# Head norms of the dilated attention and of the output: sums in four column tiles, inverse on 128 columns, spread through memory

**Profile.** One profiled execution on the slowest core, in us unless ns is written; L12 is line 12 of the kernel. 1 busy time (PEld: TensorE's weight loads), 2 busy tenths in 40 slices (PEclk: granted clock), 3 DMA queues, 4 the chain that ended last, 5 costly groups with the idle time before them and its releaser, 6 DMA issues.

```text
span 1672.0 us, 27269 instructions
## 1 busy us (share of the span) xinstructions
PE 1637.4 (98%) x10821; PEld 1299.4 (78%) x10821; DVE 994.8 (59%) x1740; ACT 669.5 (40%) x1175; POOL 61.5 (4%) x52
## 2 busy tenths in 40 slices
PE   9989999999899999999999999999999999999998
PEld 7869999988699999878899989997454454545444
DVE  7987777669888776488667697766212212121222
ACT  2264444322654443566453577633222222322222
POOL 0100000001000000015100000000000000000000
PEclk9999999999999999999999999999999999999999
DMA  7314666743146667433312433437999999999996
GB/s 288 126 51 152 243 236 227 281 181 125 70 148 247 243 248 292 181 112 121 115 63 92 150 126 127 168 137 292 369 423 421 423 421 423 421 423 421 422 421 256
DMA packets 64157, 404.82 MB, mean 242 GB/s; under 512 B 12992, under 2 KB 14656, under 8 KB 15424
## 3 DMA queue, kind: packets, MB, share of 16 engines
q1 hardware_dynamic: 63488, 401.86, 62.0%
q10 hardware_dynamic: 576, 1.65, 0.3%
HBM read 402.04 MB, written 1.44 MB: 241 GB/s over the span
## 4 chain that ended last, share of the span: by engine, by line
PE 87%; DVE 7%; ACT 4%; issue 1%; DMA 0%; SPq 0%; DVEq 0%; ACTq 0%
PE ps L863 25%; PE ps L1476 21%; PE ps L1005 10%; PE ps L685 7%; PE ps L1451 4%; PE ps L1467 4%; DVE inv L2532 2%; PE ps L1343 1%; PE ps L1375 1%; DVE wlo L2711 1%; DVE big L2593 1%; PE ps L695 1%; PE ps L1415 1%; PE ps L1354 1%; ACT wb L1873 1%
## 5 line engine op out<-in xcount | busy, mean ns | idle before, releaser
L2330 DVE TENSOR_TENSOR wlo<-ring,whi 128x2048 fp32r<-128x2048 f32 x76 | 174.2, 2292 | 59.8 <-ACT whi L1665 59.2
L863 PE MATMUL ps<-hg_hi,wlo 128*128 128x272 f32 (+1 forms) x672 | 191.4, 285 | 0.0
L863 PE MATMUL ps<-hg_hi,whi 128*128 128x272 f32 (+1 forms) x672 | 191.0, 284 | 0.0
L863 PE MATMUL ps<-hn_lo,whi 128*128 128x272 f32 (+1 forms) x672 | 190.8, 284 | 0.0
L1476 PE MATMUL ps<-big 128*64 128x512 f32 x816 | 181.8, 594 | 0.8 <-ACT big L2154 0.8
L1476 PE MATMUL ps<-ring,big 128*64 128x512 f32 x816 | 181.7, 594 | 0.6 <-ACT big L2170 0.6
L1665 ACT ACTIVATE whi<-ring 128x2048 fp32r<-128x2048 f32 x76 | 145.0, 1908 | 74.8 <-PE ps L863 63.1
L1476 PEld LDWEIGHTS ps<-ring,big 128*64 128x64 f32 x816 | 57.3, 137 | 107.7 <-issue 107.3
L1476 PEld LDWEIGHTS ps<-big 128*64 128x64 f32 x816 | 57.5, 137 | 107.4 <-issue 106.6
L2999 DVE SCALAR_TENSOR_TENSOR big<-big,ps 128x256 f32<-128x256 f32 x34 | 16.3, 481 | 203.5 <-ACT big L2166 203.5
L685 PE MATMUL ps<-hn,ring 128*128 128x272 f32 x576 | 136.0, 393 | 0.0
(11 more groups left out here) (464 smaller groups left out, 3549.4 us busy)
## 6 DMA issues: line engine op xcount, KB each, us to landing
ring<-in_stream SPq DMA_DIRECT2D x277, 1024.0 KB, 5.2
big<-in_stream SPq DMA_DIRECT2D x102, 1024.0 KB, 12.1
h<-in_xT SPq DMA_DIRECT2D x1, 1088.0 KB, 5.2
out_xT<-h SPq DMA_DIRECT2D x4, 256.0 KB, 2.4
big<-in_consts ACTq DMA_DIRECT2D x1, 896.0 KB, 4.7
cst<-in_consts SPq DMA_DIRECT2D x1, 576.0 KB, 6.3
cs<-in_c_rows SPq DMA_DIRECT2D x1, 512.0 KB, 19.0
big<-in_consts ACTq DMA_DIRECT2D x1, 326.5 KB, 3.9
```

The costliest lines, as they stand in the source:

```text
L863: m = mm(out, a[:, at_:at_ + P], b[:, kept], start=first and i == 0, stop=last and i == 2)
L2330: v.tensor_tensor(wlo[j][:, :], ring[:, j, :], whi[d % 3][:, :], ALU.subtract).then_inc(wlo_ready, 1)
```

**Old kernel.**

- time, median of 3 runs: 1673.55 us (1673.4 to 1673.68)
- the profiled execution's own time, span: 1673.84 us, 1672.0 us
- TensorE (PE) busy: 1637.4 us, 98%
- VectorE (DVE) busy: 994.8 us, 59%
- ScalarE (ACT) busy: 669.5 us, 40%
- chain that ended last: PE 87%, DVE 7%, ACT 4%
- PE and DVE busy, 930 to 1015 us: 83.42 and 64.42 of 85 us
- PE and DVE busy, 1015 to 1070 us: 52.61 and 49.17 of 55 us

**Computes.**

```python
def _rms(t, g):
    t32 = t.astype(jnp.float32)
    return t32 * lax.rsqrt(jnp.mean(t32 * t32, axis=-1, keepdims=True) + EPS) * g.astype(jnp.float32)

# gated_deltanet, behind the recurrence
    zg = jax.nn.silu(z.astype(f32).reshape(B, S, GDN_HEADS, GDN_DV))
    o = _rms(o, norm_g) * zg
# dilated_mixture
    q = _rms(q.reshape(B, S, DIL_HEADS, DIL_HD), q_norm_g)
    k = _rms(k.reshape(B, S, DIL_HEADS, DIL_HD), k_norm_g)
```

**Modification.** For the 16 norms that are not of the convolution, TensorE sums four groups of 128 columns into four groups of 32 partitions of one bank (`tile_position`), so that root and reciprocal work on 128 columns instead of 512. The SyncE queue stores one partition of each group to device memory, 4 x 128 numbers, and loads them back as one row of 512 broadcast to all 128 partitions; VectorE then multiplies. The reciprocal (`inverse`) and the product (`dil_norm`, `y_norm`) are now two places in VectorE's program. The store and load of a norm stand in the SyncE queue behind the refill of the slot that `NORM_AFTER` names; the refills are written out instead of partly looped. A few semaphores are merged, and one memset moves from VectorE to GpSimd.

```diff
+NORM_AFTER = dict(K0="K2", K1="K3", K2="Z0", K3="Q0", Q0="Z1", Q1="Q2", Q2="Z2", Q3="V0", dq0="dq0", dq1="dq2", dq2="dk0",
+                  dk0="dk1", dk1="dk2", dk2="dv0", eq0="eq1", eq1="eq2", eq2="ek0", ek0="ek1", ek1="ek2", ek2="ev0",
+                  y0="ev1", y1="G1", y2="G3", y3="G4")
...
+        norm_rows = nc.dram_tensor("norm_rows", (len(SUMS), 4 * P), F32, kind="Internal").ap()
...
-        root2 = root[:, :, :].rearrange("p a b -> p (a b)")[:, 0:1024].rearrange("p (a b) -> p a b", a=2)
+        wide2 = root[:, :, :].rearrange("p a b -> p (a b)")[:, 0:1024].rearrange("p (a b) -> p a b", a=2)
+        root2, quick2 = (root[:, :, :].rearrange("p a b -> p (a b)")[:, o:o + 256].rearrange("p (a b) -> p a b", a=2) for o in (0, 256))
...
+            def rows_spread(name):
+
+                j = SUMS.index(name)
+                sp.wait_ge(inverse_ready, j + 1 - len(TURNED))
+                sp.dma_start(norm_rows[j].rearrange("(i c) -> i c", i=4), quick2[0:P:32, j % 2, :]).then_inc(rows_out, 16)
+                sp.wait_ge(rows_out, 16 * (j + 1 - len(TURNED)))
+                if j >= 2:
+                    sp.wait_ge(mnorm, j - 1)
+                sp.dma_start(inv2[:, j % 2, :], norm_rows[j:j + 1].to_broadcast([P, 4 * P])).then_inc(rows_in, 16)
+
+            for i in range(RING, RB0):
                 refill(i, i % RING)
...
+                for name in SUMS[len(TURNED):]:
+                    if i == B2 + PLACE[NORM_AFTER[name]] + RING:
+                        rows_spread(name)
...
-                mm(ps[:, sum_bank(j), :], ones, src, start=True, stop=True).then_inc(msum, 1)
+                if name in CONV:
+                    mm(ps[:, sum_bank(j), :], ones, src, start=True, stop=True).then_inc(msum, 1)
+                    return
+                for i in range(4):
+                    m = mm(ps[32 * i:32 * i + 32, sum_bank(j), 0:P], ones[:, 0:32], src[:, i * P:(i + 1) * P], start=True, stop=True,
+                           tile_position=(0, 32 * i))
+                m.then_inc(msum, 1)
...
-                f(root2[:, j % 2, :], ps[:, sum_bank(j), :], ACT.Sqrt, bias=e2, scale=1.0 if name in CONV else 1.0 / P)\
+                to, src = (wide2[:, j % 2, :], ps[:, sum_bank(j), :]) if name in CONV else (root2[:, j % 2, :], ps[:, sum_bank(j), 0:P])
+                if j == len(TURNED):
+                    act.wait_ge(mnorm, j)
+                f(to, src, ACT.Sqrt, bias=e2, scale=1.0 if name in CONV else 1.0 / P)\
                     .then_inc(mroot, 1)
...
+            def inverse(name):
+
+                j = SUMS.index(name)
+                dve.wait_ge(mroot, j + 1)
+                v.reciprocal(quick2[:, j % 2, :], root2[:, j % 2, :]).then_inc(inverse_ready, 1)
+
             def head_norm(name, dst, gain):
                 j = SUMS.index(name)
-                dve.wait_ge(mroot, j + 1)
-                link(v.reciprocal(inv2[:, j % 2, :], root2[:, j % 2, :]))
+                if name in CONV:
+                    dve.wait_ge(mroot, j + 1)
+                    link(v.reciprocal(inv2[:, j % 2, :], wide2[:, j % 2, :]))
+                else:
+                    dve.wait_ge(rows_in, 16 * (j + 1 - len(TURNED)))
                 d = dst.rearrange("p a b -> p (a b)")
                 v.scalar_tensor_tensor(d, d, gain, inv2[:, j % 2, :], ALU.mult, ALU.mult).then_inc(mnorm, 1)
...
             low_of("dk2")
-            dil_norm("dq2")
+            dil_norm("dq1")
+            inverse("dq2")
             value_rest(2)
             low_of("dv0")
-            dil_norm("dk0")
+            dil_norm("dq2")
+            inverse("dk0")
             next_state(2)
             low_of("dv1")
-            dil_norm("dk1")
+            dil_norm("dk0")
+            inverse("dk1")
             value_rest(3)
             low_of("dv2")
+            dil_norm("dk1")
+            inverse("dk2")
+            low_of("eq0")
+            low_of("eq1")
             dil_norm("dk2")
...
             dil_weights(2)
+            inverse("ek0")
+            low_of("ev1")
             dil_norm("ek0")
-            low_of("ev1")
-            dil_norm("ek1")
+            inverse("ek1")
             dil_mask(3)
             low_of("ev2")
+            dil_norm("ek1")
...
             low_of("G7")
             dil_weights(7)
+            inverse("y3")
+            low_of("UG0")
             y_norm(3)
-            low_of("UG0")
```

More of the change, by code:

```diff
@@ L78 @@
 TURNS2 = "K0 K1 K2 K3 V0 V1 V2 V3".split()
+TURNED = "K0 K1 K2 K3 Q0 Q1 Q2 Q3".split()
 SUMS = "K0 K1 K2 K3 Q0 Q1 Q2 Q3 dq0 dq1 dq2 dk0 dk1 dk2 eq0 eq1 eq2 ek0 ek1 ek2 y0 y1 y2 y3".split()
@@ L338, in build @@
         zeroed = sem("zeroed")
-        keep_ready = sem("keep_ready")
-        masks_rounded = sem("masks_rounded")
+        const_ready = sem("const_ready")
         h_added = sem("h_added", 16)
@@ L412, in build @@
         gate_a = sem("gate_a")
-        gate_v1 = sem("gate_v1")
-        gdiag_ready = sem("gdiag_ready")
+        gates_step = sem("gates_step")
         gb_full = sem("gb_full")
@@ L431, in build @@
         vn_zeroed = sem("vn_zeroed")
-        gtot_ready = sem("gtot_ready")
         u_full = sem("u_full")
@@ L445, in build @@
         small_moved = sem("small_moved")
-        d_cols = sem("d_cols")
         ya_ready = sem("ya_ready")
@@ L476, in build @@
         acc_full = sem("acc_full")
+        inverse_ready = sem("inverse_ready")
+        rows_out = sem("rows_out")
+        rows_in = sem("rows_in")
         block = ctx.enter_context(nc.Block())
@@ L552, in inverses_back @@
                         sp.dma_start(to[r, :, r], from_blocks[r, i].rearrange("q r c -> r q c")).then_inc(small_moved, 16)
-            T1 = (B2 + ORDER.index("V0")) // RING + 3
-            for i in range(RING, T1 * RING):
+            def rows_spread(name):
[7 more added lines that the diff above has]
+            for i in range(RING, RB0):
                 refill(i, i % RING)
@@ L654, in keep_busy @@
                     mm(ps[:, bank, :].rearrange("p (a b) -> p a b", a=4), keep, keep4, start=True, stop=True)
-            pe.wait_ge(keep_ready, 1)
+            pe.wait_ge(const_ready, 1)
             keep_busy(6, 17)
@@ L716, in scores @@
                         W(pe, "q_zeroed", 2, l)
-                        pe.wait_ge(masks_rounded, 3)
+                        pe.wait_ge(const_ready, 4)
                     W(pe, "qk_ready", 3 * head + 3, l)
@@ L1094, in decay_rows @@
             def decay_rows():
-                pe.wait_ge(gdiag_ready, 1)
+                pe.wait_ge(gates_step, 2)
                 for o, src in enumerate((gt_[:, 5, :], gt_[:, 0, :])):
@@ L1825, in keys_scaled @@
                 act.wait_ge(x_out, 4)
-                act.wait_ge(gtot_ready, 1)
+                act.wait_ge(gates_step, 4)
                 act.wait_ge(qk_full, 4)
@@ L1936, in _ @@
             conv_act("K3")
-            act.wait_ge(gate_v1, 1)
+            act.wait_ge(gates_step, 1)
             f(gt_[0:GH, 2, :], gt_[0:GH, 1, :], ACT.Ln).then_inc(gate_a, 1)
@@ L1964, in _ @@
             f(MB[:, :, :, :], MB[:, :, :, :], ACT.Exp).then_inc(d_exp, 1)
-            act.wait_ge(d_cols, 1)
+            act.wait_ge(gates_step, 3)
             f(tiny[:, 64:80], tiny[:, 32:48], ACT.Exp).then_inc(gcols, 1)
@@ L2207, in link @@
                 dve.wait_ge(chain_v, Chain.base + Chain.n)
-            v.memset(inv[:, 3, L - P // 2:L], 1.0).then_inc(keep_ready, 1)
             v.memset(small[:, 59:60], EPS2).then_inc(zeroed, 1)
@@ L2605, in decays_second @@
                 dve.wait_ge(gate_a, 1)
-                v.tensor_scalar(R(1), g8[0:GH, 3, :], 1.0, None, ALU.add).then_inc(gate_v1, 1)
-                dve.wait_ge(gate_v1, 1)
+                v.tensor_scalar(R(1), g8[0:GH, 3, :], 1.0, None, ALU.add).then_inc(gates_step, 1)
+                dve.wait_ge(gates_step, 1)
                 link(v.tensor_copy(R(0), g8[0:GH, 0, :]))
@@ L2625, in decays_third @@
                                 ident[0:GH, 0:GH].rearrange("p (a b) -> p a b", b=1).to_broadcast([GH, GH, T]), ALU.mult)\
-                    .then_inc(gdiag_ready, 1)
+                    .then_inc(gates_step, 1)
             def last_decays():
@@ L2636, in last_decays @@
                                             tiny[r, 32 + GH * p:40 + GH * p], ALU.subtract)
-                m.then_inc(d_cols, 1)
+                m.then_inc(gates_step, 1)
             def lower_part():
@@ L2683, in _ @@
             dve.wait_ge(d_exp, 3)
-            v.tensor_copy(tiny[:, 160:192].rearrange("p (c h) -> p h c", c=4), GB[:, :, 63:T:64]).then_inc(gtot_ready, 1)
+            v.tensor_copy(tiny[:, 160:192].rearrange("p (c h) -> p h c", c=4), GB[:, :, 63:T:64]).then_inc(gates_step, 1)
             def invert_blocks():
@@ L2752, in _ @@
             low_of("dq2")
-            dil_norm("dq0")
+            inverse("dq0")
             next_state(0)
             low_of("dk0")
+            dil_norm("dq0")
             value_rest(1)
             low_of("dk1")
-            dil_norm("dq1")
```

(47 more changed lines are left out.)

**Forecast.** TensorE was taken as nearly the limit from 849 to 1067 us. Sums 8.5 us plus reciprocals 4 us minus 2.5 us lost at y3 make 10 us less: 1663.5 us, range 1657 to 1670.

**Effect.** New time over old: 1.005, so close to no change.

The kernel takes 1681.63 us (median of 5, 1680.86 to 1683.71) against 1673.55 us before: ratio 1.005, 95% interval 1.0035 to 1.0065. It is 8.1 us slower; 10 us faster had been forecast. The profiled execution's span is 1679.0 us against 1672.0 us.

The account below looks back on a forecast made before the run.

Parts of the forecast that it names:

- Sums and reciprocals: At the 16 norms: shorter TensorE sums give back about 8.5 us, shorter VectorE reciprocals ahead of value_rest or masks about 4 us.
- The trips, forecast to cost 2.5 us: Store and load of the inverses through memory: mostly covered, with a loss of about 2.5 us counted only at y3.
- The trip, forecast at 4.5 us: One norm's store and load through memory: 2.0 and 1.9 us to land for similar sizes, some 4.5 us with the issue.
- The weight loads share the queue, but run several slots ahead.: SyncE queue: weight loads stand in it with the trips, but run several slots ahead; no cost was put on this.
- Most of the trip is covered: VectorE between inverse and norm: a weight subtraction of 2.3 us or more covers most of the 4.5 us through memory.
- 2.5 us lost at y3: Last norm, too little cover: 0.85 + 4.5 us replace 3.3 us; with the subtraction now ahead, about 2.5 us lost.
- 16 sums give 8.5 us, "most of it on the path": TensorE: each sum takes 0.45 to 0.5 us instead of 1.02; sixteen give about 8.5 us, since TensorE hardly waits.
- Reciprocals, about 0.85 us instead of 3.3.: VectorE, a quarter of the columns: about 0.85 us each; three of four listed give 1 to 2 us each, together about 4.
- The way to be slower that was named: Trip some 8 us from broadcast loads, VectorE waiting about 3 us more at 16 norms, half absorbed: about 1680 us; slower 0.08.

**Why the prediction was wrong.**

The main cause: VectorE waits for the trip of the inverse through memory (the store of its numbers and the load that brings them back to all partitions), and the trip is long because the SyncE queue issues a weight refill of 1 MB 0.4 us behind the load of the rows. In the kernel as changed 11 of the 16 loads have a refill so close and take 4.6 to 5.3 us; the other 5 take 3.0 to 3.3 us. With one wait added, which keeps the refill back until the rows have landed, all loads took 3.0 to 3.2 us and the kernel 1673.0 instead of 1681.6 us: 8.6 us, more than the whole loss of 8.1 us.

But without this delay the kernel would still not have been 10 us faster. Up to the start of the up-projection at the end of the stage, which comes at 1067.2 us before and at 1074.3 us with the change, the profiled executions show this:

- Sums and reciprocals, forecast to give 8.5 and 4 us: with the store and load of all norms left out it started at 1062.4 us, so they gave 4.9 us, 7.6 us less.
- The trips, forecast to cost 2.5 us: they cost 11.9 us. With the refills kept back it started at 1065.3 us, so quiet trips cost 3.0 us, near the forecast, and the refills behind the loads the other 8.9 us.

Put together by norms (dq, dk, eq and ek are those of the dilated queries and keys, y0 to y3 those of the output), each against the kernel before measured beside it:

| norms changed | time, us | before beside it | difference |
|---|---|---|---|
| dq, dk | 1670.62 | 1673.62 | -3.0 |
| and eq, ek | 1674.16 | 1673.97 | +0.2 |
| and y0 to y2 | 1675.32 | 1673.62 | +1.7 |
| and y3 (all) | 1681.63 | 1673.55 | +8.1 |

So dq and dk gain 3.0 us, eq and ek lose 3.2, y0 to y2 lose 1.5, and y3 alone loses 6.4. The interval of each difference is some 1.6 us to either side (2.5 in the last row), so the 1.5 us of y0 to y2 are not clear of noise.

- **The trip, forecast at 4.5 us.** This is the step that failed. A store of 1.6 us and a load of 3.0 us make 4.6 us: the estimate holds where the queue is quiet. From the second norm of eq on, and at two of the six norms of dq and dk, a refill had been held in the queue behind the trip, so it went out just behind the load, and the trip took 6.2 to 6.9 us. The 1.6 to 2.3 us more fall on VectorE where nothing is left to cover them; its wait for rows is 20.9 us, and 6.2 us with the refill kept back. In the trace's record of single DMA packets it is the data that comes late: in the 11 slow loads 30 to 59 of the 128 packets of the rows start behind the first packet of the refill, and the last of them ends 4.3 to 5.0 us after the issue, against 2.7 to 2.8 us in the 5 others. The Trainium skill, "DMA: Bandwidth & Descriptors", section "Queues, rings and completion order", says that the semaphore increment of a DMA lands only after every earlier write of the same DMA engine, while data writes of a later DMA may pass earlier ones. The trace agrees that the signal follows the data: the load is told as landed 0.3 to 0.5 us behind the last packet of its rows, in the quiet loads as in the slow ones.
- **"The weight loads share the queue, but run several slots ahead."** True, and the wrong question. With every trip left in the queue but its rows unread, the stage ended 0.4 us later than with no trips: late weights cost next to nothing. It was the weights that delayed the rows, not the rows the weights.
- **"Most of the trip is covered" by a weight subtraction of 2.3 us.** It did no harm for dq and dk: VectorE waited there at two norms, 1.9 us each, and with these six alone changed the kernel still gained 3.0 us. At each of the six norms of eq and ek VectorE waited 0.8 to 2.8 us; five of their six trips took 6.2 us or more. With the store and load of all norms left out, the turn of probabilities behind the last norm of ek started 6.4 us earlier, though the scores started at the same time. The product of a norm stands there ahead of the weights of the probabilities that TensorE waits for. Behind the third norm of eq TensorE stood 2.2 us by it:

```profile
979.44 0.59 PE L1082 MATMUL ps<-cst,big 128*128 128x128 f32 x3 [2.21 <-DVE big L2611]
```

- **What the prediction had no term for: the clock behind a wait.** Behind this wait the granted clock of TensorE read 0.50 from 980 to 983 us, the lower of its two levels of 1.2 and 2.4 GHz, and the projection of 48 matmuls took 7.3 instead of 5.7 us. The mean granted clock was 0.994 to 0.996 in the five executions of the change, 0.999 or 1.000 before. What the clock took of the loss by itself no run shows.
- **2.5 us lost at y3.** 6.4 us were lost. Its trip was 6.9 us, on the chain from end to end, and behind it stand the split of the output and the last output of the attention. TensorE stood 5.5 us, its granted clock read 0.50 from 1069 to 1075 us, and the twelve matmuls behind the gap took 2.90 instead of 1.58 us. That stretch in the profile (its length; busy us of matmuls, weight loads, VectorE, ScalarE and GpSimd; granted clock, DMA share, GB/s):

```profile
1069.00:1075.00 6.00, 3.27 (x15) 3.30 (x16) 3.38 (x2) 5.17 (x6) 0.00 (x0) 0.50 0.72 303
```

- **16 sums give 8.5 us, "most of it on the path".** This size was wrong too. That of one sum was right, 0.42 us instead of 1.02, so the four column tiles overlap. The Trainium skill, "TensorEngine Tiling (Array Packing)", section "Key Properties", says that tiles can load weights and multiply in parallel; the trace agrees, eight passes of 128 columns in 0.42 us. But for dq and dk the six sums gave 1.0 us, not 3: with their sums made whole again and all else kept, the scores started 1.0 us later. Four of the six sums stand right behind the matmuls whose result VectorE must subtract, where TensorE waits for VectorE in any case. What the other ten sums gave was not measured by itself.
- **Reciprocals, about 0.85 us instead of 3.3.** They took 0.95 us. With the sums of dq and dk whole, the scores still started 1.8 us earlier than before (941.55 against 943.37 us). The shorter reciprocals are the likely reason: two of them stood ahead of the subtraction that TensorE waits for, so some 0.9 us each, just under the 1 to 2 us forecast. No run shortened the reciprocals alone.
- **The way to be slower that was named**, a trip of about 8 us and 1680 us, came near in size by luck. Its reason, the broadcast of one row to 128 partitions, does not hold: that load lands in 3.0 us when nothing follows it. Nor is 1680 us its own sum: 16 waits of 3 us, half of them absorbed, are 24 us, and on top of the forecast of 1663.5 us they make 1687.5 us. Ten waits came, 20.9 us in all.

Open is how the packets of the refill hold up those of the rows. Which order of the y norms would hide the trip was not tried.

**What to carry to other kernels.**

A short transfer that an engine waits for must not have a large one issued right behind it in the same queue: a wait for its landing ahead of the next refill was worth 8.6 us here, and the refills, six buffers ahead, had the time. A median of landing times of loads that no refill follows does not price a trip that will release a held refill; look at what the queue issues next. And a matmul made shorter gains nothing where TensorE waits right behind it.

**What the runs showed of the hardware.**

A load of 256 KB landed in 3.0 to 3.3 us where no refill was close behind it, and in 4.6 to 5.3 us when a load of 1 MB was issued 0.4 us after it in the same queue; a later transfer delayed an earlier one, and the packets of the two ran mixed. Around a gap of 5.5 us on TensorE, from 1066.2 to 1071.7 us, the granted clock read 0.50 from 1069 to 1075 us, and the first twelve matmuls took 1.8 times as long.
